# Gates from raw x in fp32 in four bands, norm weights folded into the gate weights, squares moved and summed on two engines

### Which function is being tuned?

```python
def rms_norm(x, w):
    xf = x.astype(jnp.float32)
    y = xf * lax.rsqrt(jnp.mean(xf * xf, axis=-1, keepdims=True) + EPS)
    return (y * w.astype(jnp.float32)).astype(x.dtype)
...
    xn = rms_norm(x, p['norm1_w'])
    aq, ak, av, mq, mk, mv, mo, mi, mf = split_in(xn @ p['w_in'])
...
    gates = (jnp.concatenate([mi, mf], axis=-1) + p['b_gates']).astype(jnp.float32)
    ig = gates[..., :ML_HEADS].transpose(0, 2, 1)
    lf = jax.nn.log_sigmoid(gates[..., ML_HEADS:]).transpose(0, 2, 1)
```

### Which lines change?

The gate weights are padded to 32 columns (64 KB a quarter instead of 80), multiplied on VectorE by the norm's weights, and used in fp32 against the raw x in `x_stage`: of each four feature tiles, tile i goes to band i (32 rows) of PSUM, and one selecting matmul (`join_gates`) adds the bands. Gate quarters are no longer split. Squares, which overwrite `x_stage`, are taken after the gates of their quarter: they and the sums move from the loop over x to behind it and into K_. VectorE sums the even ones into tile 0, GpSimd the odd ones into tile 1, and `norms` has four matmuls for two. The core's own scale, rounding, squares and sums, the norms, the first evacuation (MK) and the steps of the gates (`gates`, `log_sigmoid`, `gates_in_order`, `forget_scan`) move later in the stream. The full load into `raw_z` waits for the gates, as its space now holds their weights.

```diff
 GATE_W = GATE_F + HEADS
+GATE_N = 4 * BAND
 G_G, G_WS, G_M, G_MM = 0, 32, 64, 96
...
-        gate_raw = rows[:].rearrange("p a r t -> p (a r t)")[0:GATE_W, 0:T]
+        gate_parts = rows[:].rearrange("p a r t -> p (a r t)")[:, 0:T]
+        gate_w = raw_z[:, 0:KT * BAND].rearrange("p (k m) -> p k m", k=KT)
+        gate_sel = raw_z[:, KT * BAND:KT * BAND + GATE_W]
...
-        def gate_bank():
-            return psum[0:GATE_W, 5:7, 0:HB]
+        def gate_bank(n_):
+            return psum[0:n_, 5:7, 0:HB]
...
+        gate_sel_ready, gates_joined, y_sum = sem("gate_sel_ready"), sem("gates_joined"), sem("y_sum")
         hi_ready, lo_ready, quarter_done = sem("hi_ready"), sem("lo_ready"), sem("quarter_done")
...
                 if t == 0:
-                    sp.dma_start(raw_quarter(s)[:, 0:4 * GATE_W], wgate[q]).then_inc(quarter_loaded[QUARTER_SLOT[s] // 2], 16)
+                    sp.dma_start(raw_quarter(s)[:, 0:GATE_N], wgate[q]).then_inc(quarter_loaded[QUARTER_SLOT[s] // 2], 16)
                 else:
...
                 if slot == Z_SLOT:
-                    return
-                if slot < RING_A:
+                    sp.wait_ge(gz_ready, 1)
+                elif slot < RING_A:
                     last = max(q for q in range(A_QUARTERS) if QUARTER_SLOT[q] // 4 == slot)
...
+            for k in range(3, KT, 2):
+                pool.wait_ge(x_sq, k + 1)
+                if k > 3:
+                    pool.wait_ge(y_sum, (k - 3) // 2)
+                nc.gpsimd.tensor_tensor(x_stage[:, 1, :], x_stage[:, 1, :], x_stage[:, k, :], ALU.add).then_inc(y_sum, 1)
+
             pool.wait_ge(rstd_ready, 2)
...
         def _(pe):
+            def gates_by_band(q):
+
+                pe.wait_ge(lo_ready, AT[0, q] + 1)
+                for chunk in range(CHUNK_OF[4 * q], CHUNK_OF[4 * q + 3] + 1):
+                    pe.wait_ge(x_loaded[chunk], 16)
+                for half in range(2):
+                    for i in range(4):
+                        k = 4 * q + i
+                        last = nc.tensor.matmul(psum[band(i), 5 + half, 0:HB], gate_w[:, k, :], x_stage[:, k, half * HB:(half + 1) * HB],
+                                                start=q == 0, stop=q == 3, skip_group_check=True)
+                last.then_inc(quarter_done, 1)
+
             def first_quarter(q):
...
                 pe.wait_ge(lo_ready, done(1, q))
+                s = AT[1, q]
                 for i in range(4):
...
                     pe.wait_ge(x_lo_ready, k + 1)
-                    for t, m in ((0, GATE_W), (1, P)):
-                        out, s = wide_bank(t) if t else gate_bank(), AT[t, q]
-                        for n_, (w, x) in enumerate(((w_hi, x_hi), (w_hi, x_lo), (w_lo, x_hi))):
-                            for half in range(2):
-                                last = nc.tensor.matmul(out[:, half, :], w[:, s % 4, i * m:(i + 1) * m],
-                                                        x[:, k, half * HB:(half + 1) * HB],
-                                                        start=k == 0 and n_ == 0, stop=k == KT - 1 and n_ == 2)
-                        if i == 3:
-                            last.then_inc(quarter_done, 1)
+                    for n_, (w, x) in enumerate(((w_hi, x_hi), (w_hi, x_lo), (w_lo, x_hi))):
+                        for half in range(2):
+                            last = nc.tensor.matmul(wide_bank(1)[:, half, :], w[:, s % 4, i * P:(i + 1) * P],
+                                                    x[:, k, half * HB:(half + 1) * HB],
+                                                    start=k == 0 and n_ == 0, stop=k == KT - 1 and n_ == 2)
+                    if i == 1:
+                        gates_by_band(q)
+                last.then_inc(quarter_done, 1)
...
                 pe.wait_ge(wide_taken, 1)
-                pe.wait_ge(x_sum, KT - 1)
+                pe.wait_ge(x_sum, KT // 2 - 1)
+                pe.wait_ge(y_sum, KT // 2 - 1)
                 for half in range(2):
-                    last = nc.tensor.matmul(psum[:, 5 + half, 0:HB], ones[:], x_stage[:, 0, half * HB:(half + 1) * HB],
+                    for i in range(2):
+                        last = nc.tensor.matmul(psum[:, 5 + half, 0:HB], ones[:], x_stage[:, i, half * HB:(half + 1) * HB],
+                                                start=i == 0, stop=i == 1)
+                last.then_inc(norm_done, 1)
+
+            def join_gates():
+                pe.wait_ge(gate_sel_ready, 1)
+                pe.wait_ge(rstd_ready, 1)
+                for half in range(2):
+                    last = nc.tensor.matmul(psum[0:GATE_W, 5 + half, 0:HB], gate_sel, gate_parts[:, half * HB:(half + 1) * HB],
                                             start=True, stop=True)
-                last.then_inc(norm_done, 1)
+                last.then_inc(gates_joined, 1)
...
                     own_quarter(t, q, *STREAM[t])
+                    if STREAM[t] == (0, MQ, 1) and q == 0:
+                        norms()
+                    elif STREAM[t] == (0, MQ, 1) and q == 3:
+                        own_norm()
+                    elif STREAM[t] == (0, MQ, 3) and q == 3:
+                        join_gates()
                     continue
...
                         mean_squares(h)
-                elif (n, q) == (K_, 1):
-                    norms()
-                elif (n, q) == (K_, 3):
-                    own_norm()
                 elif (n, q) == (V_, 0):
...
             def split(s):
-                if s >= A_QUARTERS:
+                if s >= A_QUARTERS or ORDER[s][0] == 0:
                     return
...
                     act.wait_ge(quarter_done, s - 3)
-                n_ = QUARTER if ORDER[s][0] else 4 * GATE_W
-                nc.scalar.activation(w_hi[:, s % 4, 0:n_], raw_quarter(s)[:, 0:n_], ACT.Copy).then_inc(hi_ready, 1)
+                nc.scalar.activation(w_hi[:, s % 4, :], raw_quarter(s), ACT.Copy).then_inc(hi_ready, 1)
...
                 act.wait_ge(x_lo_ready, k + 1)
+                act.wait_ge(quarter_done, done(0, k // 4))
                 nc.scalar.activation(x_stage[:, k, :], x_stage[:, k, :], ACT.Square).then_inc(x_sq, 1)
...
                     split(s)
-                if k:
-                    square(k - 1)
             split(8)
-            square(KT - 1)
             split(9)
-            act.wait_ge(own_scaled, 1)
-            nc.scalar.activation(mine_hi[:], x_mine[:], ACT.Copy).then_inc(own_hi, 1)
-            nc.scalar.activation(x_own_raw[:], x_own_raw[:], ACT.Square).then_inc(own_sq, 1)
             split(10)
+            for k in range(4):
+                square(k)
             split(11)
+            for k in range(4, 8):
+                square(k)
+
+            def own_high():
+                act.wait_ge(own_scaled, 1)
+                nc.scalar.activation(mine_hi[:], x_mine[:], ACT.Copy).then_inc(own_hi, 1)
+
+            def own_squares():
+                act.wait_ge(own_hi, 1)
+                nc.scalar.activation(x_own_raw[:], x_own_raw[:], ACT.Square).then_inc(own_sq, 1)
+
             act.wait_ge(smalls_loaded, 16)
...
                     split(s + 4)
+                if t and STREAM[t] == (0, MQ, 1) and q == 3:
+                    norms()
+                elif t and STREAM[t] == (0, MQ, 2) and q == 2:
+                    own_norm()
                 if t == 0 or len(STREAM[t]) == 3:
...
                         first_stages(h, q)
+                elif (n, q) == (K_, 0):
+                    for k in range(8, 11):
+                        square(k)
+                    own_high()
                 elif (n, q) == (K_, 1):
-                    norms()
+                    for k in range(11, 14):
+                        square(k)
                 elif (n, q) == (K_, 2):
+                    for k in range(14, KT):
+                        square(k)
+                elif (n, q) == (K_, 3):
+                    own_squares()
+                elif (n, q) == (MV, 0):
                     log_sigmoid()
-                elif (n, q) == (MV, 0):
-                    own_norm()
                 elif (n, q) == (MV, 1):
...
                     return
-                dve.wait_ge(hi_ready, s + 1)
-                n_ = QUARTER if ORDER[s][0] else 4 * GATE_W
-                nc.vector.tensor_tensor(w_lo[:, s % 4, 0:n_], raw_quarter(s)[:, 0:n_],
-                                        w_hi[:, s % 4, 0:n_].bitcast(f32), ALU.subtract).then_inc(lo_ready, 1)
+                if ORDER[s][0] == 0:
+                    k = 4 * ORDER[s][1]
+                    dve.wait_ge(*quarters_loaded(s))
+                    nc.vector.tensor_tensor(gate_w[:, k:k + 4, :], raw_quarter(s)[:, 0:GATE_N].rearrange("p (k m) -> p k m", k=4),
+                                            sm[:, S_N1 + k:S_N1 + k + 4].unsqueeze(2).broadcast_to([P, 4, BAND]), ALU.mult
+                                            ).then_inc(lo_ready, 1)
+                    return
```

(61 more changed lines are left out.)

### Where does the old version spend its time?

How to read it: one execution, slowest core, us unless ns; L and a number is a source line. 1 busy time by engine, 2 the same in 40 slices (tenths; PEclk the granted TensorE clock), 3 DMA queues, 4 the chain that set the end, 5 groups by cost and what they waited for, 6 DMA issues and landing times.

```text
span 964.7 us, 14892 instructions; the slowest of 8 cores (959.0 to 964.7 us)
## 1 busy us (share of the span) xinstructions
PE 909.7 (94%) x6307; PEld 541.6 (56%) x6307; DVE 367.6 (38%) x770; ACT 280.0 (29%) x566; POOL 21.2 (2%) x55
## 2 busy tenths in 40 slices
PE   6999999999999999999997899999999898889988
PEld 5988788777778888888883423333332222222222
DVE  6988855675576454546436201101000110010001
ACT  6766644546446343434332102001000100010000
POOL 1010100000000000000000000000000000000000
PEclk9999999999999999999999999999999999999999
DMA  8887762666556345305289999999999999999994
GB/s 254 271 229 219 164 180 77 133 179 159 153 143 151 98 129 175 97 1 173 69 270 330 336 338 339 330 338 339 336 329 339 336 334 336 338 335 337 334 333 183
DMA packets 58803, 230.12 MB, mean 239 GB/s; under 512 B 7008, under 2 KB 7648, under 8 KB 39280
## 3 DMA queue, kind: packets, MB, share of 16 engines
q1 hardware_dynamic: 57168, 225.01, 73.2%
q0 software_dynamic: 1280, 3.93, 3.0%
q10 hardware_dynamic: 288, 0.22, 0.1%
HBM read 227.31 MB, written 1.83 MB: 238 GB/s over the span
## 4 chain that ended last, share of the span: by engine, by line
PE 71%; DMA 23%; DVE 3%; ACT 2%; issue 1%; SPq 0%; POOL 0%; DVEq 0%; ACTq 0%
PE psum L684 31%; PE psum L931 20%; DMA raw_x<-in_mlp 11%; PE psum L702 6%; DMA raw_m<-in_mlp 4%; DMA raw_a<-in_mlp 3%; DMA raw_g<-in_mlp 3%; PE psum L687 3%; PE psum L666 3%; PE psum L782 1%; PE psum L793 1%; PE psum L791 1%; PE psum L773 1%; PE psum L775 1%; DMA raw_a<-in_proj 1%
## 5 line engine op out<-in xcount | busy, mean ns | idle before, releaser
L684 PE MATMUL psum<-x_parts,w_hi 128*128 128x512 f32 x896 | 279.9, 393 | 0.0
L1362 DVE TENSOR_TENSOR w_lo<-raw_a,w_hi 128x512 fp32r<-128x512 f32 (+1 forms) x228 | 153.8, 684 | 142.5 <-ACT w_hi L1063 142.2
L1063 ACT ACTIVATE w_hi<-raw_a 128x512 fp32r<-128x512 f32 (+1 forms) x228 | 140.5, 623 | 204.8 <-PE psum L684 170.6
L684 PEld LDWEIGHTS psum<-x_parts,w_hi 128*128 128x128 f32 x896 | 165.7, 188 | 32.7
L684 PE MATMUL psum<-x_parts,w_lo 128*128 128x512 f32 x448 | 175.0, 391 | 0.0
L684 PEld LDWEIGHTS psum<-x_parts,w_lo 128*128 128x128 f32 x448 | 84.1, 188 | 18.1
L931 PE MATMUL psum<-raw_x,xn_T 128*32 128x512 f32 x768 | 86.0, 593 | 6.2 <-DMA raw_x<-in_mlp 6.2
L1345 ACT ACTIVATE hid<-relu 128x512 f32<-128x512 f32 x16 | 10.1, 630 | 255.6 <-DVE relu L1803 255.4
L931 PE MATMUL psum<-raw_x,hid_T 128*32 128x512 f32 x648 | 73.9, 595 | 5.1 <-DMA raw_x<-in_mlp 5.0
L1803 DVE TENSOR_SCALAR relu<-psum,rstd 128x512 f32<-128x512 f32 x16 | 11.7, 751 | 171.1 <-PE psum L931 170.3
L931 PEld LDWEIGHTS psum<-raw_x,xn_T 128*32 128x32 f32 x768 | 24.0, 110 | 64.7 <-issue 50.1
(11 more groups left out here) (321 smaller groups left out, 931.0 us busy)
## 6 DMA issues: line engine op xcount, KB each, us to landing
raw_x<-in_mlp SPq DMA_DIRECT2D x58, 1024.0 KB, 34.2
raw_a<-in_proj SPq DMA_DIRECT2D x224, 256.0 KB, 5.0
raw_a<-in_mlp SPq DMA_DIRECT2D x25, 1024.0 KB, 34.4
raw_w<-in_mlp SPq DMA_DIRECT2D x12, 1024.0 KB, 33.9
raw_m<-in_mlp SPq DMA_DIRECT2D x12, 1024.0 KB, 34.4
raw_x<-in_core SPq DMA_DIRECT2D x10, 1024.0 KB, 9.7
raw_g<-in_mlp SPq DMA_DIRECT2D x7, 1024.0 KB, 33.0
raw_r<-in_mlp SPq DMA_DIRECT2D x7, 1024.0 KB, 33.3
```

The costliest lines, as they stand in the source:

```text
L684: last = nc.tensor.matmul(one_bank(u), stationary, x[:, k, 0:SEQ], start=start, stop=stop)
L1063: nc.scalar.activation(w_hi[:, s % 4, 0:n_], raw_quarter(s)[:, 0:n_], ACT.Copy).then_inc(hi_ready, 1)
L1362: nc.vector.tensor_tensor(w_lo[:, s % 4, 0:n_], raw_quarter(s)[:, 0:n_], w_hi[:, s % 4, 0:n_].bitcast(f32), ALU.subtract).then_inc(lo_read ...
```

### How long did it take before?

| | |
|---|---|
| median of 3 runs | 958.46 us |
| the profiled execution, its own time | 966.49 us |
| its span, slowest core (7) | 964.7 us |
| spans of the eight cores | 959.0 to 964.7 us |
| TensorE (PE) busy | 909.7 us, 94% |
| PE weight load (PEld) busy | 541.6 us, 56% |
| VectorE (DVE) busy | 367.6 us, 38% |
| ScalarE (ACT) busy | 280.0 us, 29% |
| GpSimd (POOL) busy | 21.2 us, 2% |
| granted clock of TensorE, mean of each core | 0.995 to 1.000 |

### What was expected?

TensorE was taken to bound the first 120 us and on to the output projection. Terms 9.0 - 1.9 - 3.3 - 1.3 - 2.5 gave 0 won, with 0.5 us allowed: 958.0 us, no change, range 954.2 to 961.2 us.

### What happened to the run time?

The kernel now needs 1.8% more time.

The changed kernel takes 977.53 us (median of 6 runs), the kernel before 958.72 us on the same chip: a ratio of 1.0179, with a 95% interval of 1.0164 to 1.0195. By the ratio it is slower by about 17 us (the two medians lie 18.8 us apart), outside the range of the prediction. One of the six runs (1036.27 us) is in no ratio or comparison here, nor are runs like it of the other kernels, as the cores of one die or of both had a lower clock in them and took longer.

What follows compares the result with a forecast made beforehand.

Steps and rivals of the forecast that it cites:

- The first 120 us are bound by TensorE: First 120 us and on to the output projection: TensorE bounds almost without break, VectorE holding it up once, by 1.09 us.
- The opening block shrinks by 9.9 us, or about 9: Opening gates and MK, 27.95 us: the gates' 14.0 us become 4.1, less some because x arrives only just in time.
- Two norm and two joining matmul pairs more, 1.9 us: TensorE's added work: two more norm matmuls and two joining the bands, each pair taken as the norm's 0.97 us.
- A stall of 3.3 us behind the fourth split: Own quarters of MQ: own squares and their 2.95 us reduction follow the fourth split, where the ring holds 2.8 us of work.
- VectorE spends 11.13 us beside the 11.13 us of the 16 own quarters: Own quarters of MQ: TensorE takes 0.70 us each, and VectorE is as long beside them, so it has no slack.
- The norm on ScalarE and the evacuation of MK: In the same stretch as the own quarters of MQ: both fall there and cost 1.3 us.
- The one stall beside MV grows by 2.5 us: In MV: the gates' VectorE steps start about 3 us further in, so the 1.09 us stall grows by some 2.5 us.
- The strongest way to the other side: Stalls are half the estimate, as VectorE catches up during TensorE's norm matmuls: 954.5 us; faster had chance 0.36.

### Why was the prediction wrong?

The forecast was no change, 958.0 us, with a range of 954.2 to 961.2 us. The main cause of the 17 us that were lost: behind the loop over x TensorE waits for VectorE. The change moves the squares, their sums and the own rows' work out of that loop, where VectorE then stands idle for more than a third of the time (busy 6.1 of 10 us from 20 to 30 us, 10.0 before), into K_ (the wide tile behind the loop) and the 16 own quarters of MQ behind it, where each of TensorE's quarters needs a split from VectorE; and GpSimd's share of the sums slows VectorE just there. On core 0 the fifth own quarter of MQ began 13.2 us after K_ had ended, where only 2.8 us of work stood between. With the sums on VectorE alone, the own work back ahead of K_ and the squares and sums back in the loop, the stage V_ (the first behind the second set of own quarters) began at 93.7 us instead of 102.5 (86.2 in the kernel before), and the ratio fell from 1.0179 to 1.0084; with the sums left out too, V_ began at 91.3; with the norms, the evacuation of MK and the gates' steps also at their old places it began at 86.7 and the kernel took about 1.001 times the time of the one before, by two executions. So of 16.3 us at V_, 8.8 belong to sharing and the place of squares, sums and own work, 2.4 more to VectorE's load of sums, 4.6 to the late steps, and 0.5 is left.

Step by step:

- *The first 120 us are bound by TensorE, so what they win or lose reaches the end.* The second half held on core 0: 16.3 us at V_ are 16.25 us at the end of the projections and 14.5 us at the end of its span, though cores 2, 3 and 7 gave back 4 to 11 us in the output projection and the MLP. The first half left out how near VectorE was: from 20 to 60 us it had been busy for 8.5 to 10 of every 10 us.
- *The opening block shrinks by 9.9 us, or about 9.* It shrank by 5.2 on core 0, from 27.1 to 21.9 us, and then TensorE waited 1.57 us for the first split of K_, whose weights ScalarE had awaited for 3.43 us from DMA. The fp32 gates cost about what was forecast (1.1 us per group, 4.4 us at full rate, for 4.1). What fell short is the rest of the block: half of the old block was taken as saved, its slow start too, but the first 5.5 us of the new one hold work that takes 2.7 us later in it, and behind them its gaps add up to some 1.9 us, where x arrives late (ScalarE waits for it 0.3 to 1.0 us at a time).
- *Two norm and two joining matmul pairs more, 1.9 us.* The norms took 2.6 us, at half rate, for 0.8, and the join 1.1: 2.9 us more.
- *A stall of 3.3 us behind the fourth split, as the own squares and their 2.95 us reduction meet 2.8 us of work in the ring of split quarters.* **This is the step that failed.** It priced only the own squares and the reduction, and left out the sums, the scaling and the rounding that queue ahead of them on the same engine, and GpSimd's effect on each. The fifth own quarter began 10.4 us late instead: 7.1 us are waits for VectorE (3.34, 1.75 and 1.98 us), and in the rest the four quarters ahead of it took about 6.1 us for 2.8 at the lower clock. Seven GpSimd sums that nothing reads, put into the kernel before, made it 0.78% slower by themselves: VectorE's 576-column operations went from 0.75 and 0.81 to about 1.97 us. In the changed kernel the same sharing stretches 7.2 us of VectorE's work to 15.7 us, while the seven sums taken off it save only 4.7; giving them back to VectorE made the kernel 3.5 us faster by the ratio, with V_ 2.0 us earlier. The Trainium skill, SBUF — State Buffer, section "SBUF: two separate sides", says that a VectorE operation with two SBUF inputs and a GpSimd operation that reads SBUF share a port pair that only one of them has at a time, for its whole instruction. By that rule each VectorE operation waits for one of GpSimd's, and the trace agrees: 160, 512, 576 and 1536 columns all grew by about 1.2 us, not in proportion, where one of GpSimd's sums takes 1.43 us.
- *VectorE spends 11.13 us beside the 11.13 us of the 16 own quarters, so it has no slack.* That was TensorE's pace: back to back, splits start 0.60 us apart (four in 2.49 us), so VectorE has about 0.1 us of slack in each quarter, too little for what was put in front of them.
- *Nothing was said of the clock.* Behind the wait of 3.3 us TensorE was granted 0.50, its level of 1.2 GHz, from 48 to 60 us, and a quarter took 1.27 for 0.70 us. With the waits filled by matmuls that nobody needs, the clock stayed at 1.00 there and V_ began 1.8 us earlier, 0.5 of which stood already at the fifth own quarter. The Trainium skill, TensorE: Matmul & The Clock Gate, section "What's actually happening", names an idle state of 1.2 GHz and a busy one of 2.4; the trace shows both.
- *The norm on ScalarE and the evacuation of MK cost 1.3 us.* The waits there were 0.59 and 0.35 us, 0.94 in all.
- *The one stall beside MV grows by 2.5 us.* It grew by 2.75, from 1.08 to 2.10 and 1.73, and behind the second wait the clock was 0.50 (from 92 to 94 us), which made own Q 4.4 us longer in all. With the gates' steps put back it was 1.08 us again. The mechanism was right, and the size lacked the clock.
- *The strongest way to the other side* was taken to be a faster kernel. Slower had a chance of 0.27, but the way it went, by VectorE's whole load and by a second engine's sums, was not named.

The mechanism that was forecast, a late reduction that holds up the splits, was there, but the sum stopped at the named operations instead of adding up all that VectorE does between K_'s first split and the fifth own quarter's: by the old durations seven sums (4.7 us), the own work (6.3), seven splits (4.2) and the gates' copy and selection (1.1), 16.3 us beside 15.4 us of TensorE's work. That alone leaves no slack, and the sharing then adds 8.4 us (15.65 us for 7.24).

What stays open: why the gates' cheaper arithmetic wins nothing in the end even with everything else at its old place and the sums left out. The opening block was then 3.3 us shorter on core 0 and the way from there to the own quarters 3.9 us longer: the norms' eight records took 1.7 us for 0.8, the join 1.1, and waits at and in K_ 1.3. In that block ScalarE was busy for 10.0 of 10 us (from 20 to 30 us), rounding x and squaring; whether a split of the squares over the engines would free the gain was not tried. Nor was it tried what brings the clock of 0.81 in the MLP: in four of five executions of the changed kernel two to four cores had a mean clock of 0.953 to 0.957, and in 7 of 18 of the kernel before some had 0.96 to 0.97.

### What carries over to other kernels?

Before work is moved off the bound engine, add up for each engine all that stands between two hand-overs, not only the operation that moved: here VectorE was already busy for 85 to 100% of the stage, so a shorter TensorE block could only turn into waits, and moving work out of the loop left VectorE idle where it had time and full where it had none. Giving part of VectorE's two-input sums to GpSimd took nothing off VectorE while both ran: it saved 4.7 us and cost 8.4. And once a fast engine has been made to wait, look at the granted clock behind the wait.

### What did the runs show of the hardware that was not expected?

- A VectorE operation with two SBUF inputs beside GpSimd sums of 128x576 fp32 grew by about 1.2 us whatever its size (a 160-column split from 0.46 to 1.70 us, a 1536-column product from 1.75 to 2.99), and GpSimd's sums came 2.2 us apart for 1.43 alone. A VectorE reduction of 1536 columns with one input took 3.07 us beside a GpSimd sum, which took 1.45; elsewhere such reductions took 2.80 to 2.95 and the sum 1.43, so neither waited for the other.
- In the changed kernel cores 0 and 1 were granted a clock of 0.81 from 580 to 720 us, between the levels of 0.50 and 1.00. It is no mean of these two: each half microsecond from 640 to 656 us shows 0.81. Core 3, in the same MLP, had 1.00 from 600 to 800 us. Cores 0 and 1 processed 156 matmul records per 20 us for 188, and ended 2 us behind the slowest of the others.
